# Merging two recorded operation streams by a list scheduler with estimated times instead of by their lengths

**Profile.** How to read it: one execution, slowest core, us unless ns; L and a number is a source line. 1 busy time by engine, 2 the same in 40 slices (tenths; PEclk the granted TensorE clock), 3 DMA queues, 4 the chain that set the end, 5 groups by cost and what they waited for, 6 DMA issues and landing times. The chain is left out here.

```text
span 1621.5 us, 17946 instructions; the slowest of 8 cores (1611.0 to 1621.5 us)
## 1 busy us (share of the span) xinstructions
PE 940.8 (58%) x5187; PEld 444.6 (27%) x5187; DVE 722.1 (45%) x1200; ACT 691.7 (43%) x1503; POOL 164.3 (10%) x281
## 2 busy tenths in 40 slices
PE   0200010166666666666652666668699769796977
PEld 0000000133423433333321333223343333243333
DVE  0200930123433433433441666663389348825972
ACT  0000010045455455454443444444288438825861
POOL 1000000000000000000001111110045005401520
PEclk9855555578888788788785888888799879997989
DMA  9995326300000000000009945541099329904941
GB/s 139 84 105 61 47 79 171 46 1 1 1 1 1 0 1 0 1 1 0 1 4 153 145 64 72 71 64 42 28 119 133 61 43 136 134 40 62 133 53 53
DMA packets 134803, 95.46 MB, mean 59 GB/s; under 512 B 29854, under 2 KB 124534, under 8 KB 134498
## 3 DMA queue, kind: packets, MB, share of 16 engines
q0 software_dynamic: 99808, 58.50, 29.1%
q1 hardware_dynamic: 34898, 35.82, 12.8%
HBM read 133.73 MB, written 13.14 MB: 91 GB/s over the span
## 5 line engine op out<-in xcount | busy, mean ns | idle before, releaser
L768 PE MATMUL bank<-h2T,Wup 128*128 128x512 bf16 x1408 | 343.9, 402 | 21.3 <-ACT tails L784 16.9
L768 PEld LDWEIGHTS bank<-h2T,Wup 128*128 128x128 bf16 x1408 | 138.2, 102 | 222.5 <-issue 96.6
L820 PE MATMUL bank<-W_down,actT 128*128 128x512 bf16 x704 | 162.9, 397 | 34.9 <-DVE actT L792 34.9
L786 DVE SCALAR_TENSOR_TENSOR cbuf<-upx,cwT,cbuf 128x512 f32<-128x512 f32 x176 | 131.8, 749 | 77.7 <-ACT upx L781 68.9
L186 POOL DMA_DIRECT2D Wup<-w_up x88 | 77.0, 875 | 783.3 <-POOLq L91 547.7
L779 ACT ACTIVATE cbuf<-bank,cwT 128x512 f32<-128x512 f32 x176 | 135.7, 771 | 16.5 <-PE bank L768 16.1
L788 DVE SCALAR_TENSOR_TENSOR cbuf<-upx,cwT,cbuf 128x512 f32<-128x512 f32 x176 | 132.2, 751 | 18.3
L209 ACT ACTIVATE junk<-bank 128x512 bf16<-128x512 f32 (+1 forms) x70 | 41.7, 596 | 193.7 <-PE bank L820 110.0
L318 PE MATMUL bank<-W_in,xnT 128*128 128x512 bf16 (+3 forms) x448 | 94.5, 356 | 39.7 <-ACT ug L323 36.6
L373 PE MATMUL bank<-W_out,aT 128*128 128x512 bf16 (+1 forms) x288 | 93.3, 497 | 34.9 <-DVE lnst L330 32.5
L781 ACT ACTIVATE upx<-bank 128x512 f32<-128x512 f32 x176 | 105.2, 598 | 17.0 <-ACT cbuf L779 1.1
(11 more groups left out here) (152 smaller groups left out, 1208.6 us busy)
## 6 DMA issues: line engine op xcount, KB each, us to landing
Wup<-w_up POOLq DMA_DIRECT2D x88, 512.0 KB, 6.8
h_all<-xh SPq DMA_DIRECT2D x18, 512.0 KB, 17.0
y<-h_all SPq DMA_DIRECT2D x16, 512.0 KB, 2.6
h_all<-h_all SPq DMA_DIRECT2D x12, 512.0 KB, 9.6
W_down<-w_down POOLq DMA_DIRECT2D x2, 2816.0 KB, 46.9
W_in<-w_in POOLq DMA_DIRECT2D x4, 896.0 KB, 19.0
W_out<-w_out POOLq DMA_DIRECT2D x2, 1024.0 KB, 37.4
scr<-mvs SPq DMA_DIRECT2D x1, 1536.0 KB
```

Of the source, the lines that this page charges most:

```text
L768: ins = e.matmul(B[bi][:], lhsT=Wup[s][:, kc, t2 * 128:(t2 + 1) * 128], rhs=h2T[:, kc, :], start=(kc == 0), stop=(kc == 7))
L786: P.add("dve", lambda e, c=c, ux=ux, w1=w1: e.scalar_tensor_tensor(out=c[:], in0=ux[:, 1:513], scalar=w1, in1=c[:], op0=ALU.mult, op1=ALU. ...
L820: ins = e.matmul(B[bi][:], lhsT=actT[:, p, tb * 128:(tb + 1) * 128], rhs=W_down[:, p, half * 512:(half + 1) * 512], start=(p == 0), stop=( ...
```

**Old kernel.**

| what | before |
|---|---|
| time, median of 2 runs | 1631.67 us (1623.78 to 1639.57) |
| the profiled execution's own time | 1623.01 us |
| its span on the slowest core | 1621.5 us |
| TensorE matmul busy, whole span | 940.8 us (58%) |
| VectorE busy | 722.1 us (45%) |
| ScalarE busy | 691.7 us (43%) |
| mean granted TensorE clock, 8 cores | 0.804 to 0.807 |

**Task.**

```python
xn = rms_norm(x, g_pre_mix)
q, k, v, u, vg = split(xn @ w_in + b_in)          # 1024 -> 512, 128, 128, 512, 512
attn = sink_window_attn(q, k, v)                  # blocks of 128 queries, 256 keys, 8 heads, 2 kv heads
u = gelu(u); vn = layer_norm(gelu(vg))
gm = u * (tril(w_s) @ vn + b_s)                   # chunks of 128 tokens
mixed = concat([rms_norm(attn), rms_norm(gm)]) @ w_out
h = x + rms_norm(mixed, g_post_mix)
up = rms_norm(h, g_pre_ffn) @ w_up                # 1024 -> 5632
gate, val = split(causal_depthwise_conv3(up))
y = h + rms_norm((gelu(gate) * val) @ w_down, g_post_ffn)
```

**Change tried.** Between two streams the merge no longer compares how many operations are done. It estimates each operation's duration from the sizes of its outputs, keeps the time at which each engine would be free and each operation ready (dependencies inside its own stream only, every step beginning at zero), and always adds the operation that could start first; a tie goes to the stream that is less far on. Each stream keeps its own order. The operations themselves, their buffers and their banks are the same.

```diff
--- before.py
+++ after.py
@@ -51,6 +51,86 @@
                 self.add(*a[ia]); ia += 1
             else:
                 self.add(*b[ib]); ib += 1
+
+    @staticmethod
+    def _estimate(op):
+        eng, fn = op[0], op[1]
+        rec = []
+
+        class _Stub:
+            def __getattr__(self, name):
+                def call(*a, **kw):
+                    out = kw.get("out", a[0] if a else None)
+                    n = 1
+                    try:
+                        for d in out.shape[1:]:
+                            n *= int(d)
+                    except Exception:
+                        n = 512
+                    rec.append((name, n))
+                    return self
+                return call
+        try:
+            fn(_Stub())
+        except Exception:
+            return 1.0
+        t = 0.0
+        for name, n in rec:
+            if eng == "pe":
+                t += 0.03 + n / 1200.0
+            elif name == "dma_start":
+                t += 2.0
+            else:
+                t += 0.12 + n / 1000.0
+        return max(t, 0.05)
+
+    def merge_sched(self, *streams):
+        streams = [st for st in streams if st]
+        isbank = lambda k: isinstance(k, str) and len(k) == 2 and k[0] == "B" and k[1].isdigit()
+        deps, est = [], []
+        for st in streams:
+            lastw, readers, dl = {}, {}, []
+            for i, (eng, fn, r, w, dma) in enumerate(st):
+                w2 = list(w) + [k for k in r if isbank(k)]
+                d = set()
+                for k in r:
+                    if k in lastw:
+                        d.add(lastw[k])
+                for k in w2:
+                    if k in lastw:
+                        d.add(lastw[k])
+                    d.update(readers.get(k, ()))
+                for k in r:
+                    readers.setdefault(k, []).append(i)
+                for k in w2:
+                    lastw[k] = i
+                    readers[k] = []
+                dl.append(d)
+            deps.append(dl)
+            est.append([self._estimate(op) for op in st])
+        free = {}
+        fin = [dict() for _ in streams]
+        ptr = [0] * len(streams)
+        while True:
+            best = None
+            for s_, st in enumerate(streams):
+                i = ptr[s_]
+                if i >= len(st):
+                    continue
+                eng = st[i][0]
+                ready = max([fin[s_][d] for d in deps[s_][i]] + [0.0])
+                start = max(ready, free.get(eng, 0.0))
+                key = (start, i / len(st))
+                if best is None or key < best[0]:
+                    best = (key, s_, i, eng, start)
+            if best is None:
+                break
+            _, s_, i, eng, start = best
+            end = start + est[s_][i] + 0.15
+            fin[s_][i] = end
+            free[eng] = end
+            ptr[s_] += 1
+            self.add(*streams[s_][i])
 
     def sem(self, name):
         if name not in self.sems:
@@ -652,7 +732,7 @@
                 for j in range(1, NB):
                     opsB = P.record(lambda: stageB(j))
                     opsA = P.record(lambda: stageA(j + 1)) if j + 1 < NB else []
-                    P.merge(opsB, opsA)
+                    P.merge_sched(opsB, opsA)
                 P.emit()
         if MAXPH < 3:
             return nc
```

**After the run.** New time over old: 0.9685, so faster.

The kernel after takes 1576.02 us (median of 11 runs) against 1626.56 us of before (median of 10): a ratio of 0.9685, with an interval of 0.9662 to 0.9708, or 50.5 us less. The ratio is that of the fast runs: in a few executions one die ran at a lower granted clock, and these are left out of it. The profiled execution's span is 1575.5 us, 46.0 less than before. All of the gain comes from the attention stage. From the first exponentials of the scores to the last (16 whole steps), the stage shrank from 488.90 to 439.00 us, by 49.9; the rest of the profiled execution took 3.9 us more.

The account below looks back on a forecast made before the run. No engine was taken as full; TensorE idles at hand-overs. Per step -2.12 -2.02 +1.2 +1.2 -1.3, about -3 us, times 17 about -52 us, gave 1578 us, 8 in 10 between 1552 and 1610.

Parts of the forecast that it names:

- Where the change acts and how many steps there are: The change acts only in the attention stage, 17 steps of about 30.7 us; sample and feed-forward parts stay as they are.
- The wait of 2.12 us before the last projection and of 2.02 us before the output projection: Two TensorE idle times in each attention step, both forecast to go: -2.12 and -2.02 us a step.
- The order that was to do it: TensorE at step end: transposes of the mix, projection u, first output half, projection vg, second half; no size of its own.
- The transposes of the mix would wait 2.2 us instead of 1.03: In each attention step the transposes come earlier and wait longer for the normalised mix: +1.2 us a step.
- The scores would wait about 1.2 us more: The next step's scores wait behind the later layer norm of vg: about 1.2 us more than 3.55.
- 1.3 us a step from output matmuls at the higher clock: Output projection matmuls, 5.30 us for 16 at the lower clock, would partly run at the higher one: -1.3 us a step.
- Two table loads a step would vanish: Neighbouring gelus on ScalarE spare one gelu table load of 1.28 us and one reload after it in each attention step.
- The sum: All terms of an attention step together: about -3 us a step, times 17 about -52 us of a 522 us stage.
- The way to a slower kernel: ScalarE's queue puts vg chain and second half's squares ahead of next exponentials by over 5 us: 1665 us; slower, chance 0.06.

**Why the prediction was right.**

The main cause of the measured 50.5 us is that the output projection no longer waits behind the vg half of the next block. Over the 16 steps of the stage its wait of 32.5 us went and its matmuls fell from 82.5 to 58.5 us, 56.5 us together; everything else in the stage gave 6.6 us back. Three queues changed together for this: the gating norm ahead of the gelu of u on ScalarE, the transposes of the mix ahead of projection vg on TensorE, and the copy of the transposes ahead of the sum over the gelu of vg on VectorE. With only that copy put back behind the sum, the kernel took 1628.74 us, as long as before (1628.6). With these moves alone in the middle of the old order it took 1580.48 us, the whole gain. ScalarE's move alone gave 1639.66 us and the moves on TensorE and VectorE without ScalarE's gave 1646.63 us, both slower than before.

So VectorE's move and ScalarE's are each shown to be needed. That TensorE's is needed too is read from a trace: with ScalarE's move alone the mix was ready 3.59 us before its transposes began, since they stood behind projection vg. No run left out TensorE's move by itself. The two slower runs are slow in different ways. Without ScalarE's move TensorE waited 85.1 us for the mix instead of 14.1. With ScalarE's move alone its waits fell by 6.1 us, but its matmuls took 24.2 us longer, at a granted clock of 0.76 instead of 0.83.

Point by point:

- **Where the change acts and how many steps there are.** Right: the stage went from 488.90 to 439.00 us over 16 steps, which is 49.9 us of the kernel's 50.5.
- **The wait of 2.12 us before the last projection and of 2.02 us before the output projection would go.** Right in size: they summed to 34.5 and 32.5 us over the stage and are 8.6 us and none after, so 1.6 and 2.0 us a step went.
- **The order that was to do it.** Wrong in part. The prediction put the transposes of the mix ahead of projection u, and projection vg between the two halves of the output projection, with the gelu of u hidden under the first half. In the trace projection u runs ahead of the transposes, both halves follow projection vg back to back, and the gelu of u and its table load are hidden under the wait for the mix and its transposes (2.10 us and 1.01 us in one step). The copy of the transposes lies under projection vg, not under projection u. The same two waits go either way.
- **The transposes of the mix would wait 2.2 us instead of 1.03.** Right: 34.0 us in 16 waits, 2.1 each.
- **The scores would wait about 1.2 us more.** Nearly: 75.7 us instead of 60.5 in 17 waits, 0.9 more each. But the prediction left out that the first transposes of the next block, 20.1 us of waits before, would wait 0.2. Front and tail of the step cancel within a few us: with the middle of the new order alone the kernel took 1580.48 us.
- **1.3 us a step from output matmuls at the higher clock.** Right for these matmuls, over-sized as a net term. They took 24.0 us less, 1.5 a step (5.30 us for 16 in a step before, 3.63 after). But the prediction left out that other matmuls would get slower: those of the input projections took 13.6 us more (projection vg 1.89 us before, 2.79 after), and TensorE's busy time in the stage fell by only 7.6 us, 0.5 a step.
- **Two table loads a step would vanish.** They did, and the prediction gave them no term of their own in the sum. That did little harm: two loads fewer with the order on TensorE and VectorE kept was 0.7% slower than before, and with no loads in either order the new one stayed 40 us ahead, 10 us less than with them.
- **The sum.** Forecast about 3 us a step, 52 us; measured 49.9 us in the stage and 50.5 in the kernel. The missed wait of the first transposes (1.25 us a step) and the over-sized clock term (0.8) nearly cancelled, so that the total is closer than its terms is luck.
- **The way to a slower kernel,** ScalarE putting the vg chain ahead of the next exponentials by over 5 us, did not come about: the scores' wait grew by 0.9 us a step.

With the copy put back behind the sum, its input was complete at 609.4 us, yet it ran only at 615.19, behind a sum that VectorE had waited 5.97 us for. By the Trainium skill ("Perfetto Trace Analysis", Tensor Engine Instruction), ScalarE, VectorE and GpSimd are strict FIFO; the trace agrees.

A table load took 1.283 us, and the gelu of u started 0.01 us after its end (603.02 plus 1.28, then 604.31 in the kernel after). The Trainium skill ("ScalarE: Activation LUTs", What ACT_TABLE_LOAD costs) adds 1380 ns of drain to 1283 ns of load for a switch; the drain is not seen here. The Trainium skill's rule to group functions by table set ("ScalarE: Activation LUTs", Rules for kernel authors) is met by ScalarE's move alone, which took 1639.66 us against 1628.6.

What stays open: how much of the copy's effect is the lower clock. Putting it back behind the sum lengthened the stage by 53.0 us, of which about 11 were idle time of TensorE and 40.8 longer matmuls; between before and after the split was the other way round, 42 and 8. Nor is it known why the matmuls took 24.2 us longer with ScalarE's move alone, when TensorE waited less. No run held the clock fixed.

**What to carry to other kernels.**

When two independent streams share in-order engines, look for an operation that is ready but stands behind one that waits for the other stream, and follow it across all queues of its chain: here the move on ScalarE alone cost 0.7%, the moves on TensorE and VectorE alone 1.1%, the new order without VectorE's move gave nothing, and with all three it gave 3.1%. Here a scheduler that orders by estimated start times found the whole set at once, with rough estimates and no knowledge of table loads. Fewer table loads or less idle time of an engine are no gain by themselves: the run with two loads a step fewer and 6.1 us less waiting was the slower one. Count what the next operation in the queue waits for, and look at how long the matmuls behind a wait take.

**What the runs showed of the hardware.**

Taking out all table loads gave 64 us in the old order (1628.6 times 1 minus 0.9607), where the stage had 66 loads of 1.283 us, 85 us, and 52 us in the new order, where it had 34, 44 us. In the 16 whole steps of the slowest core the stage became 55.3 us shorter in the old order (488.9 to 433.6), for 64 loads of 82 us together, and 40.9 us in the new one (439.0 to 398.1), for 32 loads of 41 us; over the eight cores of the new order it was 40.5 to 51.7. So a part of the loads was hidden in the old order, while in the new one their own time or more went. Not all of that is ScalarE's time: TensorE's matmuls took 13.9 us less there (312.81 to 298.95).

A wait ahead of the output projection cost more than its idle time: the same 16 matmuls of the output projection took 5.30 us after a wait of 2.23 us and 3.63 us right behind projection vg. Over the stage this held in every order that was run. In the four with a wait ahead of the output projection (before, before without loads, ScalarE's move alone, and the copy put back; 23.8 to 35.6 us of waits in the 16 steps) its 256 matmuls took 81.4 to 88.6 us, and in the four without such a wait 58.0 to 59.9 us. In one run a single swap on VectorE raised TensorE's busy time in the stage from 312.81 to 353.64 us with the same matmuls.
